# The gate's middle convolution tap on VectorE instead of ScalarE, in an encoder block with differential attention

## The chip, the cores and the metric

One Trainium2 chip, all 8 of its cores. Each core works on one of the 8 sequences of the batch and exchanges nothing with the others. The metric is the device time of the slowest core in microseconds (us). A core has TensorE (PE, matrix products), VectorE (DVE), ScalarE (ACT), GpSimd (POOL) and SyncE (SP, which here only issues DMAs). Each engine works its own list of instructions in order and meets the others at semaphores.

## The reference

The layer takes x of 4096 positions by 1024 channels per sequence. What matters of it:

```python
h = rms_norm(x, g_mix_pre)
u = h @ W_mix_in                      # conv group and attention group
y_conv = short_conv_mixer(u[:1536])   # B * conv3(C * h_in), group RMSNorm
y_att  = diff_attention(u[1536:])     # 4 heads, two softmaxes each, ALiBi, SubLN
x = x + rms_norm(concat(y_conv, y_att) @ W_mix_out, g_mix_post)

h = rms_norm(x, g_ffn_pre)
gu = dwconv3(h @ W_up, conv_w, conv_b)     # 2 x 2816 channels
gate, up = split(gu)
x = x + rms_norm((silu(gate) * up) @ W_down, g_ffn_post)

def dwconv3(x, w, b):                      # centred, one weight per channel and tap
    xp = pad(x, 1 on both sides of the positions)
    return xp[:, :-2] * w[0] + xp[:, 1:-1] * w[1] + xp[:, 2:] * w[2] + b
```

The change concerns `x[t] * w[1] + b`, the middle tap with its bias, for the 2816 gate channels.

## The kernel before

Everything is held transposed: channels on the 128 partitions, positions along the free dimension. A first stage (to about 240 us) normalises x and makes keys, values and queries. Then one long loop runs over 1408 attention steps g: 11 chunks of 384 positions (the last has 256) x 4 heads x 32 key blocks. A step is a pair of score matmuls (L844), an exp on ScalarE (`act_exp`: L1095, or L1090 for diagonal blocks after `dve_diag`, L1175, has put the ALiBi distances on), and 6 matmuls with the values (L856). 128 steps are one window, about 215 us.

The dense work is interleaved with the steps of the window after its own chunk, in units of one matmul: first, in the first window, the projections of the conv group; later for each chunk b the mixing product `M`, the norms `1` and `2`, then 22 pairs `G` (gate) and `U` (up) of 128 channels each (L913), the down projection in two halves `D` and `E` (L925), and the norm `3`. A class `Dense` fixes beforehand in which step each product starts and ends (`DN.start`, `DN.done`, read by `due`). A pair `G`, `U` comes about every 3.3 steps (a window has some 616 units, a pair 16 of them, over 128 steps).

What follows a product on ScalarE, VectorE and POOL is written as generators, one for each kind of work. Each yields the step in which its next piece is due and then issues it. An engine's program goes through the steps; in each it issues first what belongs to attention and then what is due of each generator, in a fixed order of generators (`parts`). So the order on every engine is fixed when the program is built, and an engine that waits holds everything behind it.

For pair number jj (column j of chunk b), with three buffers of each of `rg`, `ru`, `g0`, `u0` (NGB = 3), the chain is:

- ScalarE, `act_raw` (L1025): copies gate and up products out of PSUM into `rg` and `ru`, one step after each product. The gate's copy waits until `at` of pair jj - 3 is written (`v_gt`), since that operation reads `rg`. The copy also frees the PSUM bank for TensorE.
- ScalarE, `act_mg` (L1036): the gate's middle tap and bias into `g0`, two steps after the product. It waits for the raw copy (`a_raw`) and for POOL's product of pair jj - 3, which reads `g0` (`l_gu`).
- VectorE, `dve_taps`: for the gate waits for `act_mg`, then the two outer taps (L1301, L1303) onto `g0`. For the up half it does the middle tap itself (L1299, a tensor_scalar with both bias and weight), then the same two outer taps onto `u0`.
- ScalarE, `act_t` (L1046): tanh(g0 / 2) into `rg`, up to 7 steps later. 21 times its activation table must be loaded first, since the norms' Ln and Exp use another.
- POOL, `pool_gu` (L737): u0 = g0 * u0, after both outer taps of the up half.
- VectorE, `dve_at` (L1338): at = (rg + 1) * u0, the input of the down projection.

VectorE's list has beside these the PSUM copies of `M`, `D` and `E` (L1273, L1278, L1281), the accumulation of attention (L1196 to L1210), its normalisation (L1218 to L1240), and the residual operations (L1348, L1366, L1378). Its generators stand in the order z, yo, dense, taps, at, h2, x1, y, fins.

Of the kernel before, what the change touches and what calls it, by code (L numbers as in the profile page):

```python
# [11 lines left out]
ALU = mybir.AluOpType  # L12
AF = mybir.ActivationFunctionType
# [7 lines left out]
P_CW, P_GCONV, P_FW, P_FB = 32, 44, 49, 181  # L21
# [7 lines left out]
NCH = 11  # L29
# [57 lines left out]
NGB = 3  # L87
# [24 lines left out]
def chunk_n(c):  # L112
    return min(CW, S_LEN - CW * c)
# [154 lines left out]
def build_program():  # L268
# [82 lines left out]
    g0, rg, ru = ([A.alloc(f"{x}{i}", [128, 388], F32) for i in range(2)] for x in ("g0", "rg", "ru"))  # L351
# [17 lines left out]
    def pcol(c):  # L369
        return par[:, c:c + 1]  # L370
# [28 lines left out]
    def due(*p):  # L399
        return DN.done[DN.of[p]]  # L400

    def at_by(b, j):
        p = ("DE"[j // 11], b, 0)
        s = DN.start[DN.of[p]]
        return s + (j % 11) * (due(*p) - s) // 11
# [21 lines left out]
    def ffn_no(b):  # L427
        return chunk_n(b) + (b == NCH - 1)

    with ExitStack() as st:  # L430
        def S(name):
            return st.enter_context(nc.semaphore(name))
# [24 lines left out]
        d_xr = [S(f"d_xr{i}") for i in range(NXR)]  # L457
        d_yw, d_x1, d_out, d_ya = S("d_yw"), S("d_x1"), S("d_out"), S("d_ya")
        l_s1, a_s2, l_s3, l_m1, l_m3 = (S(x) for x in ("l_s1", "a_s2", "l_s3", "l_m1", "l_m3"))
        a_raw, a_mg, v_mu, v_t0, v_t2, a_t, v_gt, l_gu, v_x1, v_h2c, v_h2, v_y = (S(x) for x in (  # L460
            "a_raw", "a_mg", "v_mu", "v_t0", "v_t2", "a_t", "v_gt", "l_gu", "v_x1", "v_h2c", "v_h2", "v_y"))

# [523 lines left out]
        def act_sq(e, c):  # L988
            b = c % 2
            if c > 0:  # L990
                e.wait_ge(d_xt[b], 16 * (c // 2 + (1 if b else 0)))
                e.wait_ge(p_ms, c)
            for k in range(8):
                if c == 0 and k % 2 == 0:
                    e.wait_ge(d_x0[k // 2], 16)
                e.activation(sqb[:, k, :], xt[b][:, k, :], AF.Square).then_inc(a_sq, 1)
            e.wait_ge(p_ms, c + 1)
            if c >= 2:
                e.wait_ge(v_h, 8 * (c - 1))
            e.activation(msb[b][:, :], ps[6 + b], AF.Ln, bias=eps6, scale=1.0).then_inc(a_ln, 1)  # L1000
            e.wait_ge(a_ln, c + 1)
            e.activation(msb[b][:, :], msb[b][:, :], AF.Exp, scale=-0.5).then_inc(a_rstd, 1)
# [21 lines left out]
                            e.wait_ge(v_t2, 2 * (jj - NGB) + 2)  # L1024
                        e.activation((rg, ru)[x][jj % NGB][:, 0:no + 2], bank(DN.of[kind, b, j])[:, 0:no + 2], AF.Copy).then_inc(a_raw, 1)  # L1025

        def act_mg(e):
            for b in range(NCH):
                no = ffn_no(b)
                for j in range(22):  # L1030
                    yield due("G", b, j) + 2
                    jj = 22 * b + j
                    e.wait_ge(a_raw, 2 * jj + 1)
                    if jj >= NGB:
                        e.wait_ge(l_gu, jj - NGB + 1)
                    e.activation(g0[jj % NGB][:, 0:no], rg[jj % NGB][:, 1:1 + no], AF.Identity, bias=pcol(P_FB + j),  # L1036
                                 scale=pcol(P_FW + j * 3 + 1)).then_inc(a_mg, 1)

        def act_t(e):
            for b in range(NCH):  # L1040
                no = ffn_no(b)
                for j in range(22):
                    yield tanh_at(b, j)
                    jj = 22 * b + j
                    e.wait_ge(v_t2, 2 * jj + 1)
                    e.activation(rg[jj % NGB][:, 0:no], g0[jj % NGB][:, 0:no], AF.Tanh, scale=0.5).then_inc(a_t, 1)  # L1046
# [27 lines left out]
        def act_group(e, k, x):  # L1074
            if k > 0:
                e.wait_ge(v_yo, 2 * k)
            e.wait_ge(p_n, k + 1)
            e.activation(rb[:, :, :], slot(x, CONV_OWN), AF.Ln, bias=eps6, scale=1.0).then_inc(a_nn, 1)
            e.wait_ge(a_nn, k + 1)
            e.activation(rb[:, :, :], rb[:, :, :], AF.Exp, scale=-0.5).then_inc(a_nx, 1)  # L1080

        def act_exp(e, g):
            c, h = divmod(g // 32, 4)
            n = chunk_n(c)
            kb = ST.kb[g]
            if g >= NPT:
                e.wait_ge(p_pv, g - NPT + 1)
            if ST.kind[g] == "d":
                e.wait_ge(v_da, ST.nd[g + 1])
                e.activation(pT[g % NPT][:, :, 0:n], dsc[ST.nd[g] % 2][:, :, 0:n], AF.Exp, bias=gbd[:, 8 + h:9 + h],  # L1090
                             scale=0.125).then_inc(a_ex, 1)
            else:
                e.wait_ge(p_sc, g + 1)
                col = (T_BL + h * NSIDE + 3 * c - kb - 1) if ST.kind[g] == "l" else (T_BR + h * NSIDE + kb - 3 * c - 3)
                e.activation(pT[g % NPT][:, :, 0:n], sc_pair(g, n), AF.Exp, bias=tcol(col), scale=0.125).then_inc(a_ex, 1)  # L1095

        def act_program(e):
            e.wait_ge(v_red, 2)
            e.activation(sm[:, 4:6], sm[:, 2:4], AF.Exp).then_inc(a_le, 1)
            e.wait_ge(v_sm, 1)  # L1100
            act_sq(e, 0)
            for c in range(8):
                if c + 1 < 8:
                    act_sq(e, c + 1)
                for i in range(4):
                    e.wait_ge(p_kvq, 12 * c + 4 + i + 1)
                    e.activation(vt[:, 4 * c + i, :, 0:128], ps[(12 * c + 4 + i) % 5].rearrange("p (h f) -> p h f", h=4), AF.Copy).then_inc(a_vq, 1)
                for i in range(4):
                    e.wait_ge(p_kvq, 12 * c + 8 + i + 1)
                    if c > 0 and i == 0:  # L1110
                        e.wait_ge(d_qs, 16 * c)
                        e.wait_ge(l_gsq, 8 * c)
                    e.activation(qst[:, i, :], ps[(12 * c + 8 + i) % 5], AF.Copy).then_inc(a_vq, 1)
            parts = [Feed(f(e)) for f in (act_h, act_s2, act_norm, act_t, act_mg, act_raw)]
            for f in parts:
                f.upto(0)
            e.wait_ge(v_gb, 3)
            e.activation(gbd[:, 8:12], gbd[:, 8:12], AF.Ln, bias=eps6, scale=1.0).then_inc(a_gl, 1)
            e.wait_ge(a_gl, 1)
            e.activation(gbd[:, 8:12], gbd[:, 8:12], AF.Exp, scale=0.5).then_inc(a_ge, 1)  # L1120
            e.wait_ge(v_tab, 10)
            for g in range(ST.n + 260):
                if g < ST.n:
                    if g in DN.turn:
                        act_group(e, DN.turn[g], DN.pos[g] - 1)
                    act_exp(e, g)
                for f in parts:
                    f.upto(g)
            for f in parts:
                f.upto(LAST)  # L1130
# [152 lines left out]
        def dve_taps(e):  # L1283
            for b in range(NCH):
                no = ffn_no(b)
                for j in range(22):
                    jj = 22 * b + j
                    for x, kind in enumerate("GU"):
                        yield min(due(kind, b, j) + 2, at_by(b, j))
                        k = 2 * jj + x  # L1290
                        t = P_FW + (22 * x + j) * 3
                        r, a = (rg, ru)[x][jj % NGB], (g0, u0)[x][jj % NGB]
                        if kind == "G":
                            e.wait_ge(a_mg, jj + 1)
                        else:
                            e.wait_ge(a_raw, k + 1)
                            if jj >= NGB:
                                e.wait_ge(v_gt, jj - NGB + 1)
                            e.tensor_scalar(a[:, 0:no], r[:, 1:1 + no], pcol(t + 1), pcol(P_FB + 22 + j), op0=ALU.mult, op1=ALU.add).then_inc(v_mu, 1)  # L1299
                            e.wait_ge(v_mu, jj + 1)  # L1300
                        e.scalar_tensor_tensor(a[:, 0:no], r[:, 0:no], pcol(t), a[:, 0:no], op0=ALU.mult, op1=ALU.add).then_inc(v_t0, 1)  # L1301
                        e.wait_ge(v_t0, k + 1)
                        e.scalar_tensor_tensor(a[:, 0:no], r[:, 2:2 + no], pcol(t + 2), a[:, 0:no], op0=ALU.mult, op1=ALU.add).then_inc(v_t2, 1)  # L1303
# [121 lines left out]
        with nc.Block() as block:  # L1425
            @block.tensor
            def _(e):
                pe_program(e)

            @block.scalar  # L1430
            def _(e):
                act_program(e)

            @block.vector
            def _(e):
                dve_program(e)

            @block.gpsimd
            def _(e):
                pool_program(e)  # L1440

            @block.sync
            def _(e):
                sp_program(e)
# [37 lines left out]
```

## Time and profile before

| | us |
|---|---|
| median of 3 runs | 2854.66 |
| lowest, highest | 2851.92, 2858.62 |
| profiled execution, its own time | 2857.26 |
| span of its slowest core (core 4) | 2855.6 |
| spans of the other cores | 2841.3 to 2854.4 |

The profile is of one execution, on its slowest core; spans and rows are of core 4. Busy times are unions of an engine's instructions. The time that an engine was idle ahead of an instruction is put down to what released it. The chain of waits is followed back from the last instruction: at each step to what released it, or, where it had not waited, to the instruction before it on its engine. In its pieces in order of time, a start to the next start is what the piece contributed; "issue" is time in which nothing that the profile shows was waited for.

### The profile page before, as it was taken

Reading aid. Unit: us, or ns where it says so; the run is one execution under the profiler, and the core shown is the slowest. Engines: PE = TensorE matmul, PEld = TensorE weight load, DVE = VectorE, ACT = ScalarE, POOL = GpSimd, SP = SyncE. Lnnn points to the kernel's source line nnn. Section 1 sums busy time; section 2 is a strip of 40 time slices with the busy share of each in tenths; the row PEclk is TensorE's granted clock in tenths of the full one; section 3 lists DMA queues with packets and bytes.
Section 4 is the critical chain, followed back from the end, with each engine's and each line's share of the span. In section 5 each row is a group of like instructions: output and inputs, shape, how many; then the busy total and the mean of one; then the engine's idle time right before and its main releaser. Section 6 shows DMA issues by size and latency. Waiting matters only on the chain.

```text
span 2855.6 us, 64204 instructions; the slowest of 8 cores (2841.3 to 2855.6 us)
## 1 busy us (share of the span) xinstructions
PE 2488.5 (87%) x19582; PEld 1588.6 (56%) x19582; DVE 1898.4 (66%) x3374; ACT 1875.8 (66%) x2792; POOL 827.9 (29%) x822
## 2 busy tenths in 40 slices
PE   5997889988898899898988988998988998988865
PEld 2443555555565565565655655665655665665544
DVE  3553555557658758758757767767757768758675
ACT  3433555667767778768767768768867868767432
POOL 1333333321223133133133133133133133133332
PEclk9998999999999999999999999999999999999989
DMA  6324443453344344345344344354344354354464
GB/s 155 103 75 76 90 84 76 88 143 102 92 138 140 96 145 135 97 141 141 97 141 138 90 151 136 94 156 134 99 152 130 93 158 134 99 156 144 127 204 138
DMA packets 212310, 348.97 MB, mean 122 GB/s; under 512 B 39792, under 2 KB 105328, under 8 KB 210928
## 3 DMA queue, kind: packets, MB, share of 16 engines
q1 hardware_dynamic: 208816, 319.17, 38.2%
q0 software_dynamic: 3168, 25.69, 5.5%
q8 instruction: 175, 2.87, 0.4%
q14 instruction: 151, 1.24, 0.1%
HBM read 324.33 MB, written 61.34 MB: 135 GB/s over the span
## 4 chain that ended last, share of the span: by engine, by line
PE 46%; DVE 26%; issue 14%; ACT 5%; DMA 4%; POOL 1%; DVEq 1%; SPq 0%; ACTq 0%; POOLq 0%
PE PS L856 9%; PE PS L844 9%; PE PS L913 8%; PE PS L925 6%; PE PS L887 4%; DVE g L1301 4%; DVE u L1301 3%; DVE at L1338 3%; PE PS L900 3%; DVE u L1299 2%; PE PS L799 2%; ACT pT L1095 2%; PE PS L801 2%; DVE fb L1378 2%; PE PS L795 2%
## 5 line engine op out<-in xcount | busy, mean ns | idle before, releaser
L1095 ACT ACTIVATE pT<-PS,tab 128x768 bf16<-128x768 f32 (+1 forms) x1280 | 1105.4, 878 | 244.6 <-PE PS L844 145.1
L913 PE MATMUL PS<-h,w 128*128 128x386 bf16 (+1 forms) x3872 | 770.2, 327 | 60.2 <-DVE fb L1281 22.5
L844 PE MATMUL PS<-qz,kT 128*128 128x384 bf16 (+1 forms) x2816 | 685.1, 325 | 147.0 <-ACT pT L1095 99.0
L856 PE MATMUL PS<-vt,pT 128*128 128x129 bf16 x8192 | 686.0, 222 | 22.4 <-DVE acc L1198 10.3
L856 PEld LDWEIGHTS PS<-vt,pT 128*128 128x128 bf16 x8192 | 576.9, 99 | 211.2 <-issue 44.1
L913 PEld LDWEIGHTS PS<-h,w 128*128 128x128 bf16 x3872 | 379.9, 99 | 318.0 <-issue 95.8
L737 POOL TENSOR_TENSOR u<-g,u 128x384 f32<-128x384 f32 (+1 forms) x242 | 262.0, 1083 | 775.4 <-DVE u L1303 775.4
L925 PE MATMUL PS<-at,wd 128*128 128x384 bf16 (+1 forms) x1936 | 389.4, 328 | 35.9 <-ACT rg L1025 17.0
L844 PEld LDWEIGHTS PS<-qz,kT 128*128 128x128 bf16 x2816 | 217.7, 99 | 203.3 <-issue 188.6
L1301 DVE SCALAR_TENSOR_TENSOR g<-rg,par,g 128x384 f32<-128x384 f32 (+1 forms) x242 | 177.6, 734 | 209.2 <-ACT g L1036 208.7
L925 PEld LDWEIGHTS PS<-at,wd 128*128 128x128 bf16 x1936 | 190.0, 99 | 165.0 <-issue 59.6
L1025 ACT ACTIVATE rg<-PS 128x386 f32<-128x386 f32 (+1 forms) x242 | 116.5, 481 | 198.0 <-PE PS L913 100.1
L887 PE MATMUL PS<-hT,w 128*128 128x458 bf16 (+3 forms) x864 | 200.6, 364 | 27.4 <-DVE yb L1267 15.1
L1090 ACT ACTIVATE pT<-dsc,gbd 128x768 bf16<-128x768 f32 (+1 forms) x128 | 117.5, 920 | 137.7 <-DVE dsc L1175 116.3
L1303 DVE SCALAR_TENSOR_TENSOR g<-rg,par,g 128x384 f32<-128x384 f32 (+1 forms) x242 | 171.7, 710 | 26.1 <-DVE g L1301 0.9
L691 POOL TENSOR_TENSOR sq<-fb 128x384 bf16<-128x384 f32 (+1 forms) x88 | 74.7, 859 | 387.2 <-DVE fb L1281 300.6
L1036 ACT ACTIVATE g<-rg,par 128x384 f32<-128x384 f32 (+1 forms) x242 | 167.8, 693 | 3.7 <-ACT rg L1025 0.4
L1301 DVE SCALAR_TENSOR_TENSOR u<-ru,par,u 128x384 f32<-128x384 f32 (+1 forms) x242 | 150.2, 621 | 25.7 <-DVE u L1299 0.5
L1303 DVE SCALAR_TENSOR_TENSOR u<-ru,par,u 128x384 f32<-128x384 f32 (+1 forms) x242 | 146.7, 606 | 26.6 <-DVE u L1301 1.8
L1175 DVE SCALAR_TENSOR_TENSOR dsc<-absd,PS 128x768 f32<-128x768 f32 (+1 forms) x128 | 118.9, 933 | 56.6 <-PE PS L844 52.1
L1338 DVE SCALAR_TENSOR_TENSOR at<-rg,u 128x384 bf16<-128x384 f32 (+1 forms) x242 | 151.6, 626 | 1.4 <-POOL u L737 0.7
L887 PEld LDWEIGHTS PS<-hT,w 128*128 128x128 bf16 x864 | 84.0, 99 | 110.4 <-issue 44.2
(110 smaller groups left out, 2739.7 us busy)
## 6 DMA issues: line engine op xcount, KB each, us to landing
w<-wup_s SPq DMA_DIRECT2D x484, 256.0 KB, 2.8
wd<-wdn_s SPq DMA_DIRECT2D x176, 352.0 KB, 3.5
w<-wout_s SPq DMA_DIRECT2D x88, 256.0 KB, 3.1
xr<-xT SPq DMA_DIRECT2D x80, 192.0 KB, 3.5
x_s<-mix SPq DMA_DIRECT2D x40, 384.0 KB, 4.6
xt<-xT SPq DMA_DIRECT2D x7, 2048.0 KB, 11.7
xr<-x_s SPq DMA_DIRECT2D x72, 192.0 KB, 3.3
yT<-fb SPq DMA_DIRECT2D x36, 384.0 KB, 4.5
```

The lines of the kernel that those rows point to most:

```text
L737: e.tensor_tensor(u0[i][:, 0:no], g0[i][:, 0:no], u0[i][:, 0:no], op=ALU.mult).then_inc(l_gu, 1)
L844: ins = e.matmul(ps[2 * (DN.pos[g] % 2) + m][:, 0:n], kT[h][:, kb * 128:(kb + 1) * 128], qz[f % 4][:, m, 0:n], start=True, stop=True)
L856: ins = e.matmul(ps[4 + m][:, 129 * s:129 * (s + 1)], pT[g % NPT][:, m, s * 128:(s + 1) * 128], vt[:, kb, h, 0:129], start=(ST.first[g] an ...
L887: ins = e.matmul(o[:, 0:wide], w8[3 * (fc % 2) + x][:, k, :], hT[:, k, lo:lo + wide], start=(k == 0), stop=(k == 7))
L913: ins = e.matmul(o[:, 0:nn], w8[r8 % NW8][:, k, :], h2[:, k, 0:nn], start=(k == 0), stop=(k == 7))
L925: ins = e.matmul(o[:, 0:no], wd[rd % NWD][:, k, :], at[:, j0 + k, 0:no], start=(k == 0), stop=(k == 10))
L1036: e.activation(g0[jj % NGB][:, 0:no], rg[jj % NGB][:, 1:1 + no], AF.Identity, bias=pcol(P_FB + j), scale=pcol(P_FW + j * 3 + 1)).then_inc( ...
L1095: e.activation(pT[g % NPT][:, :, 0:n], sc_pair(g, n), AF.Exp, bias=tcol(col), scale=0.125).then_inc(a_ex, 1)
L1175: e.scalar_tensor_tensor(dsc[nd % 2][:, :, 0:n], absd[:, 256 - 128 * j:256 - 128 * j + n].unsqueeze(1).broadcast_to([128, 2, n]), -8.0 * S ...
L1301: e.scalar_tensor_tensor(a[:, 0:no], r[:, 0:no], pcol(t), a[:, 0:no], op0=ALU.mult, op1=ALU.add).then_inc(v_t0, 1)
L1303: e.scalar_tensor_tensor(a[:, 0:no], r[:, 2:2 + no], pcol(t + 2), a[:, 0:no], op0=ALU.mult, op1=ALU.add).then_inc(v_t2, 1)
L1338: e.scalar_tensor_tensor(at[:, j, 0:no], rg[i][:, 0:no], 1.0, u0[i][:, 0:no], op0=ALU.add, op1=ALU.mult).then_inc(v_gt, 1)
```

## The change

The generator `act_mg` and its place in ScalarE's program go. In `dve_taps` the gate gets the middle tap as a tensor_scalar (times the weight, plus the bias, as one operation), with the same waits for `a_raw` and `l_gu` that `act_mg` had, and a semaphore `v_mg` of VectorE's own between it and the first outer tap. It is issued at the outer taps' place in VectorE's order. The semaphore `a_mg` is renamed.

```diff
-            a_raw, a_mg, v_mu, ...
+            a_raw, v_mg, v_mu, ...
...
-        def act_mg(e):
-            for b in range(NCH):
-                no = ffn_no(b)
-                for j in range(22):
-                    yield due("G", b, j) + 2
-                    jj = 22 * b + j
-                    e.wait_ge(a_raw, 2 * jj + 1)
-                    if jj >= NGB:
-                        e.wait_ge(l_gu, jj - NGB + 1)
-                    e.activation(g0[jj % NGB][:, 0:no], rg[jj % NGB][:, 1:1 + no], AF.Identity, bias=pcol(P_FB + j),
-                                 scale=pcol(P_FW + j * 3 + 1)).then_inc(a_mg, 1)
-
...
-            parts = [Feed(f(e)) for f in (act_h, act_s2, act_norm, act_t, act_mg, act_raw)]
+            parts = [Feed(f(e)) for f in (act_h, act_s2, act_norm, act_t, act_raw)]
...
                         if kind == "G":
-                            e.wait_ge(a_mg, jj + 1)
+                            e.wait_ge(a_raw, k + 1)
+                            if jj >= NGB:
+                                e.wait_ge(l_gu, jj - NGB + 1)
+                            e.tensor_scalar(a[:, 0:no], r[:, 1:1 + no], pcol(t + 1), pcol(P_FB + j), op0=ALU.mult, op1=ALU.add).then_inc(v_mg, 1)
+                            e.wait_ge(v_mg, jj + 1)
```

## Rows read from the trace of the kernel before

**Rows 1.** The page's busy times: busy us, share of the span, instructions.

```profile
PE 2488.5 (87%) x19582; PEld 1588.6 (56%) x19582; DVE 1898.4 (66%) x3374; ACT 1875.8 (66%) x2792; POOL 827.9 (29%) x822
```

**Rows 2.** By stretch: us; busy PE, PEld, DVE, ACT, POOL; PE clock, DMA share, GB/s.

```profile
1430.00:1645.00 215.00, 191.26 (x1630) 127.67 (x1630) 151.23 (x274) 160.32 (x235) 59.50 (x58) 0.99 0.42 124
```

**Rows 3.** The page's chain that ended last, shares by engine.

```profile
PE 46%; DVE 26%; issue 14%; ACT 5%; DMA 4%; POOL 1%; DVEq 1%; SPq 0%; ACTq 0%; POOLq 0%
```

**Rows 4.** The list of waits: engine line <- releaser: us in total, times, longest us.

```profile
DVE g L1301 <- ACT g L1036: 208.7, 74, 5.9
...
PE PS L844 <- ACT pT L1095: 99.0, 100, 3.3
...
ACT rg L1025 <- DVE at L1338: 97.2, 60, 4.5
...
PE PS L844 <- DVE dsc L1175: 37.1, 31, 3.9
```

**Rows 5.** ScalarE by line: xcount | busy us, mean ns | idle before <-releasers.

```profile
L1036 ACT ACTIVATE g<-rg,par 128x384 f32<-128x384 f32 (+1 forms) x242 | 167.8, 693 | 3.7 <-ACT rg L1025 0.4
```

**Rows 6.** Timeline from 1509.8 us: start, us, what, [idle before].

```profile
1509.87 0.49 ACT L1025 ACTIVATE rg<-PS 128x386 f32<-128x386 f32 x1 [0.56 <-PE PS L913]
1510.25 0.90 ACT L1095 ACTIVATE pT<-PS,tab 128x768 bf16<-128x768 f32 x1
1511.04 0.71 ACT L1036 ACTIVATE g<-rg,par 128x384 f32<-128x384 f32 x1
...
1511.85 0.62 DVE L1301 SCALAR_TENSOR_TENSOR g<-rg,par,g 128x384 f32<-128x384 f32 x1 [3.94 <-ACT g L1036]
```

**Rows 7.** VectorE and POOL by line, all shapes of a line together.

```profile
L1299 DVE TENSOR_SCALAR u<-ru,par 128x384 f32<-128x384 f32 (+1 forms) x242 | 113.2, 468 | 4.2 <-ACT ru L1025 2.9 <-issue 0.4
...
L1301 DVE SCALAR_TENSOR_TENSOR g<-rg,par,g 128x384 f32<-128x384 f32 (+1 forms) x242 | 177.6, 734 | 209.2 <-ACT g L1036 208.7 <-issue 0.2
...
L1301 DVE SCALAR_TENSOR_TENSOR u<-ru,par,u 128x384 f32<-128x384 f32 (+1 forms) x242 | 150.2, 621 | 25.7 <-DVE u L1299 0.5
...
L737 POOL TENSOR_TENSOR u<-g,u 128x384 f32<-128x384 f32 (+1 forms) x242 | 262.0, 1083 | 775.4 <-DVE u L1303 775.4
```

**Rows 8.** Timeline of VectorE from 1503.7 us: the up half's middle and first outer tap.

```profile
1505.52 0.47 DVE L1299 TENSOR_SCALAR u<-ru,par 128x384 f32<-128x384 f32 x1
1506.10 0.62 DVE L1301 SCALAR_TENSOR_TENSOR u<-ru,par,u 128x384 f32<-128x384 f32 x1
```

**Rows 9.** Chain pieces: tap behind VectorE (first, last), behind ScalarE (first), tanh case.

```profile
651.37 0.06 DVE acc L1210
...
652.25 0.62 DVE g L1301
...
2812.47 0.27 DVE u L1303
...
2812.88 0.49 DVE g L1301
...
638.82 0.71 ACT g L1036
...
639.63 1.33 DVE g L1301
...
851.12 0.34 ACT g L1036
...
851.72 0.89 ACT pT L1095
```

**Rows 10.** VectorE by line, shapes apart; then one line's durations ns min/median/max.

```profile
L1299 DVE TENSOR_SCALAR u<-ru,par 128x384 f32<-128x384 f32 x220 | 104.2, 474 | 3.7 <-ACT ru L1025 2.5 <-issue 0.4
...
L1303 DVE SCALAR_TENSOR_TENSOR u<-ru,par,u 128x257 f32<-128x257 f32 x22 | 10.7, 488 | 2.3
...
L1299 DVE TENSOR_SCALAR u<-ru,par 128x257 f32<-128x257 f32 x22 | 9.0, 408 | 0.4 <-ACT ru L1025 0.4
...
L1301 DVE SCALAR_TENSOR_TENSOR g<-rg,par,g x242: 474/618/1378, 626.8 to 2812.9; 128x384 f32<-128x384 f32 x110, 128x257 f32<-128x257 f32 x11
```

More of the change, by code:

```diff
@@ L459, in build_program @@
         l_s1, a_s2, l_s3, l_m1, l_m3 = (S(x) for x in ("l_s1", "a_s2", "l_s3", "l_m1", "l_m3"))
-        a_raw, a_mg, v_mu, v_t0, v_t2, a_t, v_gt, l_gu, v_x1, v_h2c, v_h2, v_y = (S(x) for x in (
-            "a_raw", "a_mg", "v_mu", "v_t0", "v_t2", "a_t", "v_gt", "l_gu", "v_x1", "v_h2c", "v_h2", "v_y"))
+        a_raw, v_mg, v_mu, v_t0, v_t2, a_t, v_gt, l_gu, v_x1, v_h2c, v_h2, v_y = (S(x) for x in (
+            "a_raw", "v_mg", "v_mu", "v_t0", "v_t2", "a_t", "v_gt", "l_gu", "v_x1", "v_h2c", "v_h2", "v_y"))
         def sp_yo(e):
```

## The prediction

> **What bounds the kernel now.** I began with the busy shares [rows 1]: the matmul engine works 87% of the span, VectorE 66%, ScalarE 66%. Averages over stages settle nothing, so the second view is one steady stretch of 215 us in the middle, about one window of 128 attention steps [rows 2]: TensorE is busy 191.3 us, ScalarE 160.3, VectorE 151.2. By that row VectorE looks the freest of the three, and the change would load the freer engine and relieve the fuller. It is misleading, and the third view says why.
>
> The chain of waits gives TensorE 46% of the span, VectorE 26% and ScalarE 5% [rows 3]. Most of its 14% "issue" lies between two instructions of one engine. So of the two engines that the change trades between, the one with less busy time is five times as often what everything else waits for. VectorE runs its list in order, and each kind of work on it waits for the kind in front. ScalarE has slack: in rows 2 it is idle for 55 us.
>
> How does VectorE's lateness reach TensorE? The list of waits shows it [rows 4]. ScalarE's copy of the gate's product out of PSUM waits 97.2 us, 60 times, for the VectorE operation `at` that frees its buffer; the exp behind it on ScalarE is then late, and the score matmuls wait 99.0 us for exps. Directly, the score matmuls wait 37.1 us for VectorE's `dsc`. In the other direction VectorE waits 208.7 us, 74 times, for the very operation that the change moves. That is the best argument for the change.
>
> **What is removed.** 242 activations of 693 ns mean, 167.8 us of ScalarE [rows 5]. With them goes VectorE's wait for them. A sample shows how it comes about [rows 6]: the raw copy ends at 1509.87 + 0.49 = 1510.36, an exp of 0.90 is in front of the middle tap, which runs from 1511.04, and the first outer tap starts at 1511.85 after 3.94 us of idleness. The yields of the code say the same: the raw copy is due one step after the product, the middle tap two, and the step's exp comes first.
>
> **What is added.** 242 tensor_scalar operations on VectorE. The up half already has the same operation on the same shape, with its own row: 468 ns mean [rows 7], 113.2 us in all. What matters in an in-order list is from start to start. The up half's middle tap starts at 1505.52 and the outer tap that needs its result at 1506.10 [rows 8]: 0.58 us. Where VectorE was not waiting, each gate tap and everything behind it on VectorE is 0.58 us later: 242 x 0.58 = 140 us if all counted. No DMA moves. The wait for `l_gu` (POOL's product of the buffer three columns earlier) goes from ScalarE to VectorE; its cover is that ScalarE was never seen waiting for it: of the moved operation's idle time of 3.7 us POOL ended none [rows 5]. I take 0. At the other end it could wait for the whole of one POOL product, 1.08 us [rows 7], each of the 242 times, but VectorE has by then done all the taps of the column before, so nothing speaks for that. If it came, `dsc`, the PSUM copies and the `at` would queue behind it.
>
> The Trainium skill bears on this in "Perfetto Trace Analysis", section "Optimizing Scalar/DVE Operations": work that both engines can do is faster on VectorE where a perf mode exists, but with VectorE saturated it should go to ScalarE. The rows give the first half at its face (468 ns against 693 ns). Its second half speaks against the change if "saturated" is read as "on the chain" (26% against 5%) and for it if read as busy share (66% each). By the first half alone the net would be 242 x (693 - 468) ns = 54 us of engine time less; the sum below doesn't use it.
>
> **The sum along the chain.** I went through the chain in order of time and looked at each first outer tap of the gate ("DVE g L1301") and each moved activation ("ACT g L1036") on it. The first and the last of the first sort and one each of the others stand in [rows 9].
> - 147 of the 242 gate taps are on the chain. In 131 the piece ahead of the tap is another VectorE operation, no wait. Each is 0.58 us later: +76.0 us.
> - In 16 the moved activation itself is the piece ahead. From rows 6: raw copy done at 1510.36, about 0.1 us to the new operation (in rows 6 the activation ends at 1511.04 + 0.71 = 1511.75 and the tap starts at 1511.85), 0.58 us more, so the outer tap starts at 1511.04, not 1511.85. 16 x 0.81 = -13.0 us. Bounds: 0 if another path is as late, and at most the mean wait 208.7 / 74 = 2.82 less 0.58, so 2.24 x 16 = -35.8 us.
> - In 28 the moved activation is on the chain with something else behind it, mostly an exp: a tanh with its table load, the middle tap, the exp. From 851.12 [rows 9] to the exp at 851.72 is 0.60 us; 28 x 0.60 = -16.8 us. Between 0 and that.
>
> Sum: 76.0 - 13.0 - 16.8 = +46 us, ends +24 (76.0 - 35.8 - 16.8) and +76 (no relief). A path of in-order work and dependencies cannot become shorter than its own changed sum, so +46 is nearer to a floor than to a middle; the 95 gate taps off the chain, up to 95 x 0.58 = 55 us, could only add. I keep +46, since the relief on ScalarE reaches places that one path doesn't show. The profiled execution took 2857.26 us, its span is 2855.6; the median of the runs is 2854.66, 2.6 below it. 2854.7 + 46 = 2901.
>
> Where the 208.7 us of waiting go: 58 of the 74 waits are not on the chain. VectorE idled there and was in time again later. So most of that idle time is no gain; after the change VectorE works in it. What is late next is `at`, and with it the wait of ScalarE that stands at 97.2 us.
>
> **Rivals.**
> *A, the coupling breaks: faster.* VectorE waits for the gate's middle tap, so `at` is late, so the raw copy blocks ScalarE (97.2 us, 60 times), so the exps are late. If that loop starts at the moved operation, the change cuts it: the 0.58 us falls into idleness of 2.82 us, and the reliefs of 13.0 and 16.8 us come without the 76.0. 2855 - 30 = 2825. It decides if fewer than about 51 (29.8 / 0.58) of the 131 taps cost their 0.58. For it: 208.7 us is VectorE's longest wait. Against it: 131 taps on the chain have a VectorE operation ahead of them.
> *B, no change.* What is added and what is relieved cancel, or TensorE is the bound either way: 191.3 of 215 us are its own [rows 2]. 2855. Against it: VectorE's 26% of the chain.
> *C, VectorE becomes the bound of the FFN windows: much slower.* All 242 insertions count, with the same reliefs: 140 - 30 = +110, 2965. Against it: in rows 2 VectorE has 64 us idle and gets 22 x 0.58 = 13 us more.
> *D, the new operation and POOL block each other.* The gate's first outer tap takes 734 ns mean against 621 of the up half's same operation [rows 7], because POOL's product starts in the time of the gate's taps, when the up half's last tap is done; single ones took up to 1378 ns [rows 10]. If the new operation is held in the same way and the tap behind it still is, it costs another 131 x 0.113 = 15 us, and POOL's product, held for 0.47 us, makes `at` late where it is on the chain by way of POOL (few pieces; 5 us): 2855 + 46 + 20 = 2921. More likely the hold just moves from the tap to the operation in front, and costs nothing.
>
> On D the Trainium skill's "SBUF — State Buffer", "Who interferes with whom", says that a VectorE operation in a 2-port mode, tensor_scalar among them, and a POOL operation exclude each other for the whole instruction. The trace agrees that the operation runs in a faster mode: 474 ns at 384 elements against 408 at 257, 0.52 ns an element, where the outer tap needs (618 - 488) / 127 = 1.02 (the gate's first tap at its median, the up half's last tap at 257) [rows 10]. No row shows the two colliding at this operation.
>
> **Chances.** Forecast (+24 to +76, with D inside) 0.66; C, or a part of it beyond +76, 0.10; B 0.10; A 0.14. A measurement of this kernel can tell about 0.2% (6 us) from no change. Slower by more than that: 0.66 + 0.10 and a little of B, 0.77. Within: 0.09. Faster: 0.14. The likeliest case alone has 2879 to 2931. For 8 in 10 I go down into B and up to halfway to C: 2848 to 2940.
>
> **What would show it.** In the profile after: ScalarE busy falls by about 168 us to 1708, VectorE's rises by about 113 to 2011. The idle time ahead of the gate's first outer tap is nearly gone, and ahead of the new operation a wait for the raw copy stands, well under 208.7 us. ScalarE's wait for `at` grows from 97.2 us (A says it shrinks). VectorE's share of the chain rises, ScalarE's falls. The first outer tap's mean falls toward 621 and the new operation's lies above 468 by as much if the hold merely moves (D: both stay high). The forecast is wrong if the chain holds fewer gate taps with VectorE work ahead of them than before, or if the time is under 2849.

## The result

| | before | after |
|---|---|---|
| median | 2855.44 us (6 runs) | 2935.17 us (6 runs) |
| ratio | | 1.0278, 95% interval 1.0262 to 1.0293 |
| profiled execution | 2857.26 | 2933.88 |
| span of its slowest core | 2855.6 | 2932.3 (core 2) |

The change costs 80 us. Forecast were 2901 in a range of 2848 to 2940: the sign was right, the size 46 where 80 came. In some executions of any of these kernels one half of the chip ran at a lower clock and took longer; the ratios leave these out, the medians don't, and of the kernel with both taps from PSUM only the profiled execution was not of that sort.

The page after, busy times and chain by engine, and then the lines that answer to [rows 7] and [rows 10]; the last one has the new operation's durations as least, median and greatest. Line numbers have moved: L1285 is the new operation, L1293 the first outer tap (L1301 before), L1295 the second, L1330 `at`, L1291 the up half's middle tap.

```profile
PE 2495.8 (85%) x19582; PEld 1593.5 (54%) x19582; DVE 2043.0 (70%) x3616; ACT 1742.8 (59%) x2550; POOL 824.8 (28%) x822
...
PE 46%; DVE 30%; issue 13%; DMA 4%; ACT 4%; DVEq 1%; POOL 1%; SPq 0%; ACTq 0%; POOLq 0%
...
L1285 DVE TENSOR_SCALAR g<-rg,par 128x384 f32<-128x384 f32 (+1 forms) x242 | 154.6, 639 | 90.1 <-ACT rg L1025 87.5
L1293 DVE SCALAR_TENSOR_TENSOR g<-rg,par,g 128x384 f32<-128x384 f32 (+1 forms) x242 | 179.9, 743 | 25.8 <-DVE g L1285 0.5
L1295 DVE SCALAR_TENSOR_TENSOR g<-rg,par,g 128x384 f32<-128x384 f32 (+1 forms) x242 | 168.1, 695 | 26.8 <-DVE g L1293 1.9
...
L1291 DVE TENSOR_SCALAR u<-ru,par 128x384 f32<-128x384 f32 (+1 forms) x242 | 114.7, 474 | 14.3 <-ACT ru L1025 13.3
...
L1285 DVE TENSOR_SCALAR g<-rg,par x242: 403/479/1316, 627.1 to 2891.7; 128x384 f32<-128x384 f32 x110, 128x257 f32<-128x257 f32 x11
```

The wait of 208.7 us ahead of the gate's first outer tap [rows 4] is gone; ahead of the new operation one of 87.5 us for the raw copy stands in its place. VectorE's share of the chain went from 26% to 30%, ScalarE's from 5% to 4%. The new operation takes 639 ns in the mean, where the up half's same operation takes 474. The median is 479: most of the new operations take what was foreseen, and a minority takes up to 1316 ns.

The list of waits after, to be read against [rows 4]: releaser after the arrow, then us in total, times, longest.

```profile
ACT pT L1078 <- DVE dsc L1163: 141.9, 86, 6.5
ACT rg L1025 <- DVE at L1330: 138.2, 62, 5.5
...
PE PS L844 <- ACT pT L1083: 113.2, 103, 5.3
DVE g L1285 <- ACT rg L1025: 87.5, 48, 3.2
...
PE PS L844 <- DVE dsc L1163: 52.1, 33, 4.8
```

ScalarE's waits for `at` and for `dsc` (116.3 us before) have grown. The score matmuls wait 14 us more for exps, although ScalarE has less to do, and 15 us more for `dsc`. The same stretch of the trace as in [rows 2]:

```profile
1430.00:1645.00 215.00, 185.69 (x1561) 123.42 (x1558) 162.42 (x290) 141.61 (x204) 58.22 (x57) 0.98 0.41 122
```

TensorE gets through 1561 matmuls in these 215 us instead of 1630 (the changed kernel is behind by then, so the two stretches don't hold quite the same steps). VectorE is busy 11 us more, ScalarE 19 us less, and VectorE's 162 of 215 is still not a full engine. The busy share alone does not explain the loss.

Summed up by engine along the whole chain, from each piece to the next, the chain of before has 1361 us on TensorE, 1107 on VectorE, 208 on ScalarE; that of after 1366, 1245, 148. So TensorE's part is the same, VectorE's grew by 138 and ScalarE's fell by 60. Of the 138, 107.7 are the new operation: it is on the chain 149 times, 137 of them with a VectorE operation ahead of it, at 0.72 us each in the mean. The 137 have a median of 0.58 us and a longest of 1.42, and sum to 99 us. Most of the rest lies in the taps around it: the gate's first outer tap has 134.3 us of the chain instead of 118.0, the up half's three operations 279 instead of 255.

TensorE's clock explains little of it. The mean granted clock of the slowest core was 0.970 before and 0.967 after, and TensorE's busy time grew by 7 us of the 80.

### The profile page after: what moved, and what is told of

It reads as the page before. It is cut to its first block, busy times and chain, and to the rows that moved or that the text cites. A ratio compares the mean times of both kernels' runs of the same rounds, so it can differ in the third digit from the quotient of the medians.

```text
span 2932.3 us, 64204 instructions; the slowest of 8 cores (2920.2 to 2932.3 us)
## 1 busy us (share of the span) xinstructions
PE 2495.8 (85%) x19582; PEld 1593.5 (54%) x19582; DVE 2043.0 (70%) x3616; ACT 1742.8 (59%) x2550; POOL 824.8 (28%) x822
## 4 chain that ended last, share of the span: by engine, by line
PE 46%; DVE 30%; issue 13%; DMA 4%; ACT 4%; DVEq 1%; POOL 1%; SPq 0%; ACTq 0%; POOLq 0%
PE PS L856 9%; PE PS L844 8%; PE PS L913 8%; PE PS L925 6%; DVE g L1293 4%; PE PS L887 4%; DVE u L1293 3%; DVE g L1285 3%; DVE at L1330 3%; PE PS L900 2%; DVE u L1291 2%; DVE fb L1370 2%; PE PS L801 2%; PE PS L799 2%; PE PS L795 2%
## 5 line engine op out<-in xcount | busy, mean ns | idle before, releaser
L856 PE MATMUL PS<-vt,pT 128*128 128x129 bf16 x8192 | 688.2, 223 | 35.8 <-DVE acc L1186 18.1
L1025 ACT ACTIVATE rg<-PS 128x386 f32<-128x386 f32 (+1 forms) x242 | 116.3, 481 | 252.1 <-DVE at L1330 138.2
L1285 DVE TENSOR_SCALAR g<-rg,par 128x384 f32<-128x384 f32 (+1 forms) x242 | 154.6, 639 | 90.1 <-ACT rg L1025 87.5
L1293 DVE SCALAR_TENSOR_TENSOR g<-rg,par,g 128x384 f32<-128x384 f32 (+1 forms) x242 | 179.9, 743 | 25.8 <-DVE g L1285 0.5
L1295 DVE SCALAR_TENSOR_TENSOR g<-rg,par,g 128x384 f32<-128x384 f32 (+1 forms) x242 | 168.1, 695 | 26.8 <-DVE g L1293 1.9
L1025 ACT ACTIVATE ru<-PS 128x386 f32<-128x386 f32 (+1 forms) x242 | 116.4, 481 | 103.5 <-PE PS L913 97.0
L1293 DVE SCALAR_TENSOR_TENSOR u<-ru,par,u 128x384 f32<-128x384 f32 (+1 forms) x242 | 150.1, 620 | 25.7 <-DVE u L1291 0.5
L1295 DVE SCALAR_TENSOR_TENSOR u<-ru,par,u 128x384 f32<-128x384 f32 (+1 forms) x242 | 146.7, 606 | 25.2
L1330 DVE SCALAR_TENSOR_TENSOR at<-rg,u 128x384 bf16<-128x384 f32 (+1 forms) x242 | 156.3, 646 | 3.6 <-ACT rg L1034 3.3
```

The source lines that it names most:

```text
L856: ins = e.matmul(ps[4 + m][:, 129 * s:129 * (s + 1)], pT[g % NPT][:, m, s * 128:(s + 1) * 128], vt[:, kb, h, 0:129], start=(ST.first[g] an ...
L1330: e.scalar_tensor_tensor(at[:, j, 0:no], rg[i][:, 0:no], 1.0, u0[i][:, 0:no], op0=ALU.add, op1=ALU.mult).then_inc(v_gt, 1)
```

## The experiments

### The two halves of the change

Add only: ScalarE keeps its tap, VectorE does the operation too.

```diff
 if kind == "G":
+    e.wait_ge(a_raw, k + 1)
+    if jj >= NGB:
+        e.wait_ge(v_gt, jj - NGB + 1)
+    e.tensor_scalar(u0[jj % NGB][:, 0:no], r[:, 1:1 + no], pcol(t + 1), pcol(P_FB + j), op0=ALU.mult, op1=ALU.add).then_inc(v_mg, 1)
+    e.wait_ge(v_mg, jj + 1)
     e.wait_ge(a_mg, jj + 1)
```

> Half the change: ScalarE keeps the gate's middle tap, and VectorE does the same tensor_scalar as well, on the same input at the same place, into the up buffer, where its result is overwritten and not used. So the cost of the added operation is seen without the relief. The changed kernel took 2935.2 us against 2855.4 (+80). Theory R (the relief of ScalarE is real and worth about 30 us, 13.0 + 16.8 in the prediction's sum, and the added operation therefore costs about 110): 2855 + 110 = 2965, 2955 to 2975. Theory N (ScalarE's relief is worth nothing, since VectorE is late anyway; the added operation costs all of the 80): 2935, 2928 to 2942. Here VectorE's idle time ahead of the gate's first outer tap, 208.7 us before, should fall to under half, since the added operation is done in it.

Relief only: from the changed kernel, the tap left out.

```diff
-    e.tensor_scalar(a[:, 0:no], r[:, 1:1 + no], pcol(t + 1), pcol(P_FB + j), ...).then_inc(v_mg, 1)
-    e.wait_ge(v_mg, jj + 1)
...
-e.scalar_tensor_tensor(a[:, 0:no], r[:, 0:no], pcol(t), a[:, 0:no], ...)
+mid = r[:, 1:1 + no] if kind == "G" else a[:, 0:no]
+e.scalar_tensor_tensor(a[:, 0:no], r[:, 0:no], pcol(t), mid, ...)
```

> The other half: no middle tap of the gate on any engine. The first outer tap takes the raw product itself as its second input, so the middle tap's weight and the gate's bias are left out of the output; all other operations and their waits are those of the changed kernel. Theory R (relief 30 us): 2855 - 30 = 2825, 2815 to 2835. Theory N (no relief): 2850 to 2856. If the prediction's floor argument holds, the difference between the changed kernel and this one is the price of the added operation: R says 110, N says 80. By the path of the kernel before alone the price was 76 for 131 taps at 0.58.

Measured: add only 2968.8 us, ratio 1.0392 (1.0350 to 1.0433), +112 us (+100 to +124). Relief only 2841.5 us, ratio 0.9944 (0.9923 to 0.9966), -16 us (-10 to -22). The wait of VectorE for ScalarE in relief only, to compare with 208.7 before, and then three of add only, where L1297 is the added operation and L1306 the tap behind it:

```profile
DVE g L1292 <- ACT rg L1025: 91.7, 54, 2.8
...
DVE u L1297 <- ACT rg L1025: 83.7, 45, 3.4
...
DVE g L1306 <- ACT g L1036: 70.3, 68, 2.7
...
DVE g L1306 <- DVE u L1297: 31.0, 174, 0.6
```

Theory R holds for the first half to 4 us; for the second the value lies between R's 30 and N's nothing, outside both ranges. Taking 168 us of activations off ScalarE, and 117 us of waiting off VectorE with them, buys 16 us. That is what "not on the chain" means. The changed kernel against relief only, 1.0278 / 0.9944 = 1.0336, gives the price of the added operation: 95 us with the relief in place, 112 without it. The halves don't quite add: 112 - 16 = 96, not 80. With these intervals that is barely clear of noise. Add only also holds more than the bare operation: the tap behind it waits for it 174 times, 31.0 us in all, where the changed kernel has one such wait of 0.5 us, and along the chain the operation has a median of 0.65 us to the next start instead of 0.58. So how the two halves act on each other was not measured cleanly.

### Who holds the new operation

A stretch of the timeline of the changed kernel: start, us, engine line, what.

```profile
670.39 0.55 DVE L1330 SCALAR_TENSOR_TENSOR at<-rg,u 128x384 bf16<-128x384 f32 x1
...
670.61 1.19 POOL L737 TENSOR_TENSOR u<-g,u 128x384 f32<-128x384 f32 x1 [4.96 <-DVE u L1295]
...
670.86 1.17 DVE L1285 TENSOR_SCALAR g<-rg,par 128x384 f32<-128x384 f32 x1
...
672.13 0.62 DVE L1293 SCALAR_TENSOR_TENSOR g<-rg,par,g 128x384 f32<-128x384 f32 x1
```

The operation that takes 0.47 us alone takes 1.17 beside POOL's product, and the tap follows 1.27 us after its start where [rows 8] have 0.58. The Trainium skill's page "SBUF — State Buffer", section "Who interferes with whom", states that a tensor_scalar in a 2-port mode and a POOL operation exclude each other. The trace agrees as far as it shows: the product runs until 671.80 and the operation beside it ends at 672.03, 0.23 us later. To price the hold by POOL's product, POOL's product was taken out of both kernels.

```diff
-e.tensor_tensor(u0[i][:, 0:no], g0[i][:, 0:no], u0[i][:, 0:no], op=ALU.mult).then_inc(l_gu, 1)
+e.memset(u0[i][:, 386:387], 0.0).then_inc(l_gu, 1)
...
 e.wait_ge(l_gu, jj - NGB + 1)        # ahead of the gate's middle tap
+e.wait_ge(a_t, jj - NGB + 1)
```

> The kernel before with POOL's product g*u taken out (a write of one unused column stands in its place and gives the same signal; a wait for the tanh guards the buffer that it read). The output lacks the factor g. It is the base for the next run. The gate's outer taps should fall from 734 and 710 ns to about 618, and the operation at from 626 to about 550, as POOL no longer holds VectorE. On the chain of before stood some 147 of each: (116 + 92 + 76) ns x 147 = 42 us. Both theories of the hold: 2855 - 42 = 2813, 2800 to 2835.

> The changed kernel with POOL's product taken out in the same way. Compared with the run before it, it gives the price of the change where POOL's product cannot hold VectorE. In the changed kernel the new tensor_scalar takes 639 ns mean, where the up half's takes 474, and the tap behind it still 743: 165 ns more than foreseen, 149 times on the chain, 25 us. Theory H (the miss of 34 us, +80 where +46 was forecast, is this hold): the difference to the run before is 46 to 60 us. Theory L (the miss lies in the path: more taps come onto the chain and the relief is less than counted; the hold only moves): the difference is 75 to 85, as with POOL's product. The new operation should fall to about 474 ns either way.

Measured: 2791.2 us (ratio 0.9773, 0.9749 to 0.9797) for before without the product, 2857.4 (1.0023, 0.9975 to 1.0070) for the changed kernel without it. The difference is 66 us by the medians, 71 by the ratios (1.0023 / 0.9773 = 1.0256). It lies between H and L: of the 80 us some 9 to 14 go with POOL's product. The interval of the second ratio alone is 27 us wide, so any share from nothing to about 30 us would fit. The larger part is there without any hold by the product, and along the chain of that kernel the new operation stands 128 times, at 0.60 us in the mean instead of 0.72. The lines of the new operation and of the taps behind it in the changed kernel without the product:

```profile
L1294 DVE SCALAR_TENSOR_TENSOR g<-rg,par,g 128x384 f32<-128x384 f32 (+1 forms) x242 | 156.4, 646 | 26.2 <-DVE g L1286 0.9
L1296 DVE SCALAR_TENSOR_TENSOR g<-rg,par,g 128x384 f32<-128x384 f32 (+1 forms) x242 | 155.5, 643 | 25.7 <-DVE g L1294 0.5
...
L1286 DVE TENSOR_SCALAR g<-rg,par 128x384 f32<-128x384 f32 (+1 forms) x242 | 126.7, 524 | 106.8 <-ACT rg L1025 100.2 <-POOL u L737 1.1 <-issue 1.1
```

All three are shorter by 52 to 115 ns, none quite down to 474 and 618. What else of POOL holds them, its squares and scalings for the norms for instance, was not tried. A miss of its own: the base fell by 64 us, not 42. The 42 counted the longer operations of VectorE only; POOL's own part of the chain also fell, from 48 to 32 us.

### Dose, direction, source and place

Half the dose: the even columns' taps on VectorE, the odd ones' on ScalarE.

```diff
-    e.wait_ge(a_mg, jj + 1)
+if kind == "G" and j % 2 == 1:
+    e.wait_ge(a_mg, jj // 2 + 1)
+elif kind == "G":
...
```

> Half the dose: the gate's middle tap of the 11 even columns of each chunk on VectorE as in the changed kernel, of the 11 odd ones on ScalarE as before. Theory P (the price is paid per operation, at the taps that lie on the chain): half of the 80 us, 2895, 2885 to 2905. Theory S (VectorE saturates: up to some load the added work falls into its idle time, and only the rest is paid): clearly less than half, 2856 to 2875.

Measured: 2897.6 us, ratio 1.0139 (1.0120 to 1.0158), +40 us, half of 80. Theory P. On the chain the new operation stands 76 times, half of 149. No first part of the load vanishes in VectorE's idle time, as theory S had it.

The opposite move: the up half's middle tap goes to ScalarE as well.

```diff
+def act_mu(e):
...
+            yield due("U", b, j) + 2
+            e.wait_ge(a_raw, 2 * jj + 2)
+            if jj >= NGB:
+                e.wait_ge(v_gt, jj - NGB + 1)
+            e.activation(u0[jj % NGB][:, 0:no], ru[jj % NGB][:, 1:1 + no], AF.Identity, bias=..., scale=...).then_inc(a_mu, 1)
...
-e.tensor_scalar(a[:, 0:no], r[:, 1:1 + no], pcol(t + 1), pcol(P_FB + 22 + j), ...).then_inc(v_mu, 1)
-e.wait_ge(v_mu, jj + 1)
+e.wait_ge(a_mu, jj + 1)
```

> The opposite move from the kernel before: the up half's middle tap (tensor_scalar, 468 ns, on VectorE) goes to ScalarE, in the form and at the distance of the gate's (from the copy in SBUF, two steps after the product). Theory P: on the chain of before the up half's middle tap stands 143 times, each 0.58 us: up to -83; the price measured for an operation of this kind in the changed kernel against the one with the tap left out was 94 us. ScalarE gets 168 us more work, worth about the 16 us that taking 168 us away from it gave, or up to 33 (the difference of the add-only kernel and the changed one): 2855 - 90 + 25 = 2790, 2775 to 2815. Theory Q (ScalarE is nearer to its limit than it seems, and its lateness replaces VectorE's: it gets to 2044 us of work): 2840 to 2870.

Measured: 2780.7 us, ratio 0.9741 (0.9727 to 0.9756), -74 us. It beats both kernels. Its page:

```profile
PE 2467.5 (89%) x19582; PEld 1576.6 (57%) x19582; DVE 1786.8 (64%) x3132; ACT 1995.3 (72%) x3034; POOL 828.9 (30%) x822
...
PE 55%; DVE 17%; issue 12%; ACT 9%; DMA 4%; POOL 1%; DVEq 1%; SPq 0%; ACTq 0%; POOLq 0%
```

and its waits:

```profile
DVE g L1309 <- ACT g L1036: 217.8, 87, 6.0
...
PE PS L844 <- ACT pT L1107: 105.0, 125, 3.2
...
ACT rg L1025 <- DVE at L1346: 28.0, 25, 3.5
PE PS L844 <- DVE dsc L1187: 23.6, 27, 4.0
```

VectorE's wait for the gate's tap is even longer than before, 217.8 us, and the kernel is the fastest of the study. ScalarE's wait for `at` is 28 us where it was 97.2, and VectorE's share of the chain 17%, to ScalarE's 9%. TensorE's busy time is 21 us lower than before, at a mean granted clock of 0.980 instead of 0.970 on the slowest core. So a part of the 74 may have come by the clock; it was not taken apart.

The gate's middle tap straight from PSUM, behind the raw copy, on ScalarE; TensorE waits for it before it reuses the bank.

```diff
 e.activation((rg, ru)[x][jj % NGB][:, 0:no + 2], bank(DN.of[kind, b, j])[:, 0:no + 2], AF.Copy).then_inc(a_raw, 1)
+if kind == "G":
+    if jj >= NGB:
+        e.wait_ge(l_gu, jj - NGB + 1)
+    e.activation(g0[jj % NGB][:, 0:no], bank(DN.of[kind, b, j])[:, 1:1 + no], AF.Identity, bias=..., scale=...).then_inc(a_mg, 1)
```

> The gate's middle tap stays on ScalarE, but reads the product in PSUM, directly behind the raw copy, instead of the copy in SBUF one exp later. TensorE may use the bank again only after it. ScalarE's copies out of PSUM of this shape take 481 ns, its SBUF activation 693: 0.21 x 242 = 51 us less work, and VectorE gets the tap an exp earlier. VectorE's wait for it, 208.7 us before, should fall to about 110 (92 us for the raw copy alone in the relief-only kernel, and some). Theory R (a relief of ScalarE and of that wait is worth 16 us at most, since VectorE is late at most taps anyway): 2840 to 2852. Theory W (the wait of 208.7 us is what costs time): 2800 to 2830. If holding the bank matters: above 2855, with the FFN matmuls' waits for ScalarE over the 21.5 us of before.

Measured: 2862.1 us, ratio 1.0021 (1.0008 to 1.0034). Its two lines that matter, the activation and VectorE's tap:

```profile
L1032 ACT ACTIVATE g<-PS,par 128x384 f32<-128x384 f32 (+1 forms) x242 | 159.3, 658 | 0.0
...
L1298 DVE SCALAR_TENSOR_TENSOR g<-rg,par,g 128x384 f32<-128x384 f32 (+1 forms) x242 | 181.1, 748 | 130.8 <-ACT g L1032 129.8 <-issue 0.4
```

VectorE's wait fell from 208.7 to 129.8 us and the time did not fall at all; it rose by 6 us. Theory W's 2800 to 2830 is far off, and R's 2840 to 2852 is missed as well, by 10 us. The expectation's 481 ns for an activation from PSUM is also wrong: it takes 658, and the plain copy is no measure for it. The edit brings a cost of its own: two activations stand back to back ahead of an exp, and the score matmuls wait for exps 117.2 us, 161 times, instead of 99.0, 100 times. What the shorter wait gained and what the later exps cost can't be told apart here, so against W this run has to be read together with relief only. The banks are not the cost: the FFN matmuls wait 22.3 us for the activation, where they waited 21.5 for the copy. Both from the list of waits:

```profile
PE PS L844 <- ACT pT L1091: 117.2, 161, 3.6
...
PE PS L916 <- ACT g L1032: 22.3, 17, 6.3
```

Both middle taps so:

> Both middle taps on ScalarE, both from PSUM, directly behind the raw copies; VectorE has only the outer taps. VectorE loses 113 us of work, ScalarE gets about 116 - 51 = 65 us more than before. Theory P: -83 to -94 for the operation off VectorE, no more than +15 for ScalarE: 2770 to 2790. Theory Q (ScalarE's lateness takes over): 2830 to 2860.

The profiled execution took 2809.1 us, the median is 2900.4, and there is no interval. The 2809.1 are 47 us under before and 28 over the kernel with both taps from SBUF: between P and Q. The exps can now be held twice in a pair of columns, and the score matmuls wait for them 225 times instead of 100:

```profile
PE PS L844 <- ACT pT L1087: 130.9, 225, 3.0
```

LAG 5 instead of 7 in the changed kernel, then in the kernel with both taps on ScalarE:

```diff
-LAG = 7
+LAG = 5
```

> The changed kernel with LAG 5 instead of 7: tanh, POOL's product and the operation at are due up to two steps earlier after their product, so at stands further ahead in VectorE's order, and the raw copy three columns later finds its buffer free sooner. Nothing is added or left out. In the changed kernel ScalarE's raw copy of the gate waits 138.2 us for at. Theory K (that wait is the way by which VectorE's load reaches TensorE): the wait falls to under half and the time to 2880 to 2915. Theory F (VectorE's own lateness reaches TensorE by many ways, dsc and the PSUM copies among them, and at moved ahead just pushes those back): 2928 to 2945, whatever becomes of that wait.

> The same LAG 5 on the kernel with both middle taps on ScalarE (2780.7 us), where the raw copy waits only 28 us for at, 25 times. Theory K: at most 10 us to gain, 2770 to 2780. Theory F: 2778 to 2790, since tanh is pulled into steps where ScalarE, at 72% busy, is behind.

Measured: 2943.4 us, ratio 1.0300 (1.0283 to 1.0317), and 2783.6 us, ratio 0.9788 (0.9727 to 0.9849). The first kernel's waits:

```profile
ACT rg L1034 <- DVE g L1295: 194.6, 108, 4.8
PE PS L844 <- ACT pT L1083: 144.2, 104, 3.8
...
ACT rg L1025 <- DVE at L1330: 14.5, 12, 2.3
```

The wait for `at` went from 138.2 to 14.5 us and the kernel got no faster, so K's forecast falls. ScalarE waits at the tanh for VectorE's taps instead, 194.6 us where the changed kernel has 27.2. The edit thus moved the wait rather than removed it: that VectorE's lateness passes through ScalarE is not refuted, only that it must pass through `at`. Of the second kernel's four runs three are 2782.2 to 2784.0 (one 2816.9), 1 to 4 us over the 2780.2 to 2781.4 without the edit, from another chip: no gain, F again.

The added operation one step earlier:

```diff
+def dve_mid(e):
...
+            yield min(due("G", b, j) + 1, at_by(b, j))
...
+            e.tensor_scalar(g0[jj % NGB][:, 0:no], rg[jj % NGB][:, 1:1 + no], ...).then_inc(v_mg, 1)
...
-(dve_z, dve_yo, dve_dense, dve_taps,
+(dve_z, dve_yo, dve_dense, dve_mid, dve_taps,
```

> The changed kernel with the added tensor_scalar one step earlier in VectorE's order, as a generator of its own: due one step after the gate's product, where before it stood directly ahead of the outer taps, two steps after. The same operations. Theory P (what is paid is VectorE's time in order, wherever it stands): 2928 to 2942. Theory L (the place is bad: a step earlier it would lie in VectorE's idle time): 2890 to 2915. If it is now held up by the raw copy, which is due in that same step, so that all behind it waits: above 2945, with VectorE's wait for the raw copy well over the 87.5 us of the changed kernel.

Measured: 2913.8 us, ratio 1.0206 (1.0191 to 1.0222), 21 us less than the changed kernel. At the upper edge of L: the place is worth a quarter of the loss. Along its chain the new operation stands 152 times as before (149), but with 0.51 us to the next piece, not 0.72: the tap that needs its result no longer follows at once, and it is held less, as its mean shows. `at` is held more (754 ns, 646 in the changed kernel); that it is the same hold, moved, is likely but not shown.

```profile
L1280 DVE TENSOR_SCALAR g<-rg,par 128x384 f32<-128x384 f32 (+1 forms) x242 | 135.2, 559 | 103.6 <-ACT rg L1025 101.0 <-ACT ru L1025 1.0 <-POOL u L737 0.8
L1338 DVE SCALAR_TENSOR_TENSOR at<-rg,u 128x384 bf16<-128x384 f32 (+1 forms) x242 | 182.6, 754 | 2.9 <-ACT rg L1034 2.7
```

## Why the prediction was right and where it was off

**The reading of the chain** over the busy shares was right: in the steady stretch the busier engine of the two got relief, the less busy one the load, and the kernel lost. The half dose (+40), add only (+112) and the opposite move (-74) all follow it.

**131 taps at 0.58 us, +76.** The count held: in the changed kernel 137 of the new operations on the chain have VectorE work ahead of them. Their median of 0.58 us from start to start is the forecast's figure too, but they sum to 99 us, since a minority is held. So this term was 23 us too small, 20 of it by the holds. (The other 12 on the chain stand where VectorE had waited; the sum had their 0.58 in the relief.) POOL's product accounts for a part: without it 124 such operations sum to 74 us along the chain, 0.59 us each. In the time of the whole kernel it accounts for 9 to 14 us only. Measured prices of the operation are 95 us with the relief and 112 without. The prediction called its sum "nearer to a floor than to a middle" and then took the floor. The 80 lie over the likeliest case's own range (+24 to +76; the lower end, 76.0 - 35.8 - 16.8, is 23). They are inside the full range only by the room that was left there for C, in which all 242 insertions count, and that did not happen. That much was luck.

**Relief, -13.0 and -16.8, together -30.** Measured -16 (-10 to -22). The bound "0 if another path is as late" was the nearer one for half of it.

**Rival D, "more likely the hold just moves".** It did not: the new operation's mean is 171 ns over 468 and the first outer tap stayed at 743 (734 before). Only the second went down, from 710 to 695. Taking POOL's product away shows 9 to 14 us of the 80 for it, with the wide interval given there; 15 was D's figure for the longer operation.

**Where the 208.7 us of waiting go.** Right: most was idle time that cost nothing. Two experiments with that wait reduced (to 91.7 and 129.8 us) gave -16 us and +6 us, the second with later exps in it. Rival A, which rested on it, is out.

**What is late next: `at`.** The wait grew as said, 97.2 to 138.2. But as a mechanism it was named too narrowly; with it nearly removed the loss stays, and ScalarE waits for VectorE at the tanh instead.

**ScalarE busy down by 168 us.** It fell by 133 (1875.8 to 1742.8). The mean of an activation counts it to its end, but the next starts before that: in [rows 9] the exp starts 0.60 us after the start of the activation, and 133 / 242 is 0.55 us each. A busy time is a union, and the sum of durations overstates what leaves it. VectorE's rose by 145 instead of 113; the hold of the new operation, 242 x (639 - 468) = 41 us, is more than the difference.

**The wait for `l_gu`, at 0.** Right: the new operation waited for POOL once, 0.8 us.

With the relief as measured (-16) and the operation as it stands on the chain (+99) the sum would be 83, where 80 came. That it comes out so near proves little: the relief was measured in a kernel with another chain, and the two halves as measured give 96.

## What to carry to other kernels

Between two engines of equal busy share, look at how often each is in the chain of waits and what stands ahead of the work there: here work put behind other in-order work of the same engine cost its start-to-start time each time it was on the chain, and idle time elsewhere on that engine didn't pay for it. A long wait at the head of an operation is no gain in store; cut it in an experiment before you count on it. And when moving work one way costs, try the other: here it gave 74 us.

## What was not expected of the hardware

The same tensor_scalar on the same shapes took 474 ns in the mean for the up half and 639 for the gate, in one kernel, for the most part by its place beside POOL's product; without the product it took 524. The medians, 474 and 479, hardly differ: a minority is held, up to 1316 ns. An activation with weight and bias per partition took 658 ns from PSUM and 693 from SBUF, while the plain copy of nearly the same size (386 columns, not 384) from PSUM took 481.
